# Row tiles 8 to 31 of a decoder layer are transposed by DMA instead of TensorE, and scaled and shifted in place

## The chip, the cores and the metric

One Trainium2 chip, eight cores. Each core runs the same program on one of the eight batch rows; nothing is exchanged between cores. The metric is the device time in microseconds of the slowest core, lower being better. TensorE (PE) multiplies, VectorE (DVE) and ScalarE (ACT) work elementwise, GpSimd (POOL) does some elementwise work and issues the weight loads, SyncE (SP) issues the other DMAs.

## What is computed

One hybrid layer on x of shape (8, 2048, 1024), in the reference's words cut to what matters here:

```python
h = rmsnorm(x, norm1_g) * (1 + sc1) + sh1            # sc, sh: per batch row and channel
proj = h @ w_in                                      # q, k, v, forget gate, conv inputs
mixed = concat(forgetting_attention(q, k, v, logf), bg * causal_dwconv(cg * xin))
x = x + g1 * (mixed @ w_out)
h2 = rmsnorm(x, norm2_g) * (1 + sc2) + sh2
u_gate, u_val = split(causal_dwconv(h2 @ w_up))      # 2 x 2816 channels
return x + g2 * ((silu(u_gate) * u_val) @ w_down)
```

Both norms scale a row (a token) by one number, and the scale and shift that follow are by channel. The matmuls want the channels on the partitions, so every normed row tile must be transposed.

## The kernel before

**Row tiles.** A row tile is 128 tokens by 1024 channels. Tiles 0 to 15 are those of the first norm, 16 to 31 the same tokens for the second norm. For each tile t there are four steps. `ns`: ScalarE sums the squares and makes the reciprocal root (L698 to L703). `xn`: VectorE multiplies the tile by it into `XN[t % 2]`, bf16 (L840); there are two XN buffers. `nb`: TensorE transposes the eight 128x128 blocks into one PSUM bank (L580). `ev`: VectorE evicts them in eight instructions of 128x128 with scale `A1` or `A2` and shift by channel (L861), into `HT` (two buffers of 512 tokens) for the first norm or `H2T` for the second. For tiles 1 and 3 ScalarE evicts instead (`ea`).

**Stages.** The first 100 us bring in weights, the conditioning product and the first four tiles. Then come four blocks (tc 0 to 3) of 512 tokens. The projection of block tc (`v`, `fg`, `qk`, `cx`, `cc`, `cb`, all L556) is merged with the attention of block tc-1 (`s` scores L623, `ex` exponentials on ScalarE L765, `p` values L640, `el` and `em` the division, L777 to L986). Within a stage the projection has 17 groups, numbered by `n`; row tiles of the next block are hung at some of these numbers. Next, the output projection (`oa`, `o`, also L556, residual added by VectorE at L994, stored to `x1d`) of tiles 0 to 11 is merged with the last attention, and row tiles 16 to 23 with it. Then the up projection of the first 1024 tokens (`u`, L657), the down projection of these tokens (`ya`, `yb`, `y`, L674, groups g 0 to 15, evicted by VectorE at L1034 and L1038), with row tiles 24 to 31 in it, and the up and down projection of the second half.

**Order.** `tensor_order` writes TensorE's order by hand, `merge` interleaves two lists by the costs in `cost`, and `build_sequence` gives every unit of every engine a planned time from a running clock `now`. All engines walk the one sorted list `SEQ` and take their own units, in order. So an instruction that waits on an engine holds all that is behind it on this engine. The planned times only set the order.

**Banks.** In the attention stages, scores hold four PSUM banks and the attention sums two; everything else (`v`, `fg`, `qk`, `fin`, `cx`, `cc`, `cb`, and also `nb`) takes turns on banks 6 and 7. A `qk` bank is freed by VectorE's copy `qc` (L903). In the first down projection `y` has six banks and `nb` banks 6 and 7.

**SyncE** loads x tile t+2 when `xn` of t is done (L1168), broadcasts the forget sums inside SBUF (`f3`, L1175), stores the output projection's tiles to `x1d` (L1195), loads X5 (L1191, L1198, L1204, L1213), and in the down projection stores an output tile (L1227), waits until it has landed and reloads `YX` (L1230).

Of the kernel before, what the change touches and what calls it, by code (L numbers as in the profile page):

```python
# [7 lines left out]
BF16 = mybir.dt.bfloat16  # L8
AF = mybir.ActivationFunctionType
ALU = mybir.AluOpType  # L10
# [3 lines left out]
NT = 16  # L14
# [11 lines left out]

    "pe_me", "pe_tr", "pe_v", "pe_fg", "pe_qk", "pe_ss", "pe_cx", "pe_cc", "pe_cb", "pe_md", "pe_g", "pe_s", "pe_a",
    "pe_o", "pe_u", "pe_y",
# [102 lines left out]
def tensor_order():  # L131

    order = []
    for tc in range(4):
        extra = {}
        if tc == 0:
            extra[0] = [("na", 4)]
        if tc < 3:
            for k, n in enumerate((3, 7, 10, 14)):
                t = 4 * (tc + 1) + k  # L140
                extra[n] = [("nb", t)] + ([("na", t + 1)] if t + 1 < NT else [])
        if tc in (1, 2):
            for k, n in enumerate((0, 2, 4, 6, 8, 9, 11, 13)):
                extra[n] = extra.get(n, []) + [("mod", 8 * (tc - 1) + k)]
        if tc == 3:
            extra[1] = [("g1", 0)]
            extra[2] = [("g1", 1)]
            for k, n in enumerate((3, 5, 7, 8, 9, 10, 11, 13)):
                extra[n] = [("fold", k)]
        proj = projection_units(tc, extra)  # L150
        order += merge(proj, attention_units(tc - 1), 1.1) if tc else proj
    outs = []

    def out_tile(t):
        return group(("oa", t)) + group(("o", t))

    outs += group(("oa", 0)) + [("fin", 3, 3)] + group(("o", 0)) + [("x5", 1)] + out_tile(1)
    for t in range(12):
        if t < 8:
            outs.append(("na", 16 + t))  # L160
        if t + 2 < 12:
            outs += out_tile(t + 2)
        if t == 5:
            outs.append(("pre",))
        if t < 8:
            outs.append(("nb", 16 + t))
    order += [("x5", 0)] + merge(outs, attention_units(3), 1.0)
    for hf in range(2):
        for n in range(2 * NJ * hf, 2 * NJ * (hf + 1)):
            order.append(("u", n))  # L170
            if n < 4:
                order += out_tile(12 + n)
            if n in (8, 9):
                order.append(("g2", n - 8))
        order.append(("yx", hf))
        if hf == 0:
            order.append(("edge",))
        order += [("ya", hf, g) for g in range(4)]
        for g in range(16):
            order.append(("yb", hf, g) if g < 4 else ("y", hf, g))  # L180
            if hf == 0 and 3 <= g <= 11:
                if g < 11:
                    order.append(("na", 24 + g - 3))
                if g > 3:
                    order.append(("nb", 24 + g - 4))
    return order


def build_sequence():
# [3 lines left out]
    def put(time, *units):  # L193
        for u in units:
            timed.append((time, len(timed), u))
# [8 lines left out]
    now = 45.0  # L204
    for u in tensor_order():
        if u[0] == "na":
            put(now, ("ns", u[1]))
            put(now + 1.8, ("xn", u[1]))
            continue
        put(now, u)  # L210
        now += cost(u)
# [64 lines left out]

def n_ev(t):

    return 8 * (t // 2 + 1) if t < 4 else 16 + 8 * (t - 3)


def product_done(idx):
# [104 lines left out]
def build_nc():  # L387
# [12 lines left out]
    with (  # L400
# [4 lines left out]
        s = {k: nc.alloc_semaphore(name=k) for k in SEMS}  # L405

        def view(off, shape, dt):
            esz = 2 if dt == BF16 else 4
            nb = int(np.prod(shape[1:])) * esz
            assert off % 4 == 0 and nb % 4 == 0 and off + nb <= ARENA_BYTES, (off, nb)  # L410
            ap = at[0:shape[0], off // 4:(off + nb) // 4]
            if dt != F32:
                ap = ap.bitcast(dt)
            if len(shape) == 3:
                ap = ap.rearrange("p (a b) -> p a b", b=shape[2])
            if len(shape) == 4:
                ap = ap.rearrange("p (a b c) -> p a b c", b=shape[2], c=shape[3])
            return ap
# [47 lines left out]
              view(O_QC, [128, 1024], F32), view(O_RS, [128, 1024], F32)]  # L466


        H2T = [view(O_WIN + c * 4096, [128, 2048], BF16) for c in range(8)]
        AC = [view(O_WIN + 32768 + i * 4096, [128, 1024], F32) for i in range(4)]  # L470
        UPAN = [view(O_SQ, [128, 8, 256], BF16), view(O_SQ + 4096, [128, 8, 256], BF16), view(O_FE, [128, 8, 256], BF16)]
        WDN = view(O_KPAD, [128, NJ, 1024], BF16)
# [39 lines left out]
        def tensor_program(pe):  # L512
# [46 lines left out]
            for u in SEQ:  # L559
# [83 lines left out]
                elif u[0] == "u":  # L643
# [11 lines left out]
                    for t2 in range(2):  # L655
                        for kc in range(8):
                            ins = pe.matmul(P[:, t2 * 512:(t2 + 1) * 512], UPAN[idx % 3][:, kc, gv * 128:(gv + 1) * 128],  # L657
                                            H2T[kc][:, hf * 1024 + t2 * 512:hf * 1024 + (t2 + 1) * 512],
                                            start=kc == 0, stop=kc == 7)
                    ins.then_inc(s["pe_u"], 1)  # L660
                elif u[0] in ("ya", "yb", "y"):
# [138 lines left out]
        def vector_program(dve):  # L800
# [16 lines left out]
            for u in SEQ:  # L817
# [13 lines left out]
                elif u[0] == "xn":  # L831
                    t = u[1]
                    dve.wait_ge(s["a_rstd"], t + 1)
                    if t >= 2:
                        dve.wait_ge(s["pe_tr"], t - 1)
                    if t == 16:
                        dve.wait_ge(s["p_fold"], 8)
                    if t >= 24:
                        dve.wait_ge(s["d_x5%d" % (t % 4)], 16 * (4 + (t - 24) // 4 + 1))
                    dve.tensor_scalar(out=XN[t % 2], in0=tile_of(t), scalar1=RSTD[:, t:t + 1], scalar2=None,  # L840
                                      op0=ALU.mult).then_inc(s["v_xn"], 1)
                elif u[0] == "ev":
                    t = u[1]
                    tc, t4 = divmod(t, 4)
# [2 lines left out]
                    if t == 0:  # L847
                        dve.wait_ge(s["v_me"], 8)
                        dve.wait_ge(s["v_a1"], 1)
                    if t < 16 and t4 == 0 and tc >= 2:  # L850

                        dve.wait_ge(s["pe_qk"], 8 * (tc - 1))
                    if t == 16:
                        dve.wait_ge(s["v_a2"], 1)
                        dve.wait_ge(s["pe_qk"], 32)
                    for c in range(8):
                        if t < 16:
                            dst, a, b = HT[tc % 2][:, c, t4 * 128:(t4 + 1) * 128], A1, MODFM[:, c:c + 1]
                        else:
                            dst, a, b = H2T[c][:, (t - 16) * 128:(t - 15) * 128], A2, MODFM[:, 24 + c:25 + c]  # L860
                        dve.tensor_scalar(out=dst, in0=P[:, c * 128:(c + 1) * 128], scalar1=a[:, c:c + 1], scalar2=b,  # L861
                                          op0=ALU.mult, op1=ALU.add).then_inc(s["v_ev"], 1)
                elif u[0] == "vc":
                    dve.wait_ge(s["pe_v"], N[u])
                    dve.tensor_copy(out=VT3[u[1]][:, :, 0:3:2, :],
# [101 lines left out]
                elif u[0] == "gb":  # L967
# [2 lines left out]
                    dve.wait_ge(s["pe_g"], k + 1)  # L970
                    if k < 2:

                        dve.wait_ge(s["pe_tr"], 16)
                    else:

                        dve.wait_ge(s["pe_a"], len(ITEMS))
# [175 lines left out]
        def sync_program(sp):  # L1152
            def rows(t):
                return slice(t * 128, (t + 1) * 128)
# [5 lines left out]
            for u in SEQ:  # L1160
                if u[0] == "xn" and u[1] + 2 < NT:
# [3 lines left out]
                    if t == 2:  # L1165

                        sp.wait_ge(s["d_wv"], 16)
                    sp.dma_start(out=X[t % 2], in_=Dm["x"][rows(t + 2), :]).then_inc(s["d_x%d" % (t % 2)], 16)  # L1168
                elif u[0] == "f3":

                    tc = u[1]
# [132 lines left out]
```

## Time and profile before

| | |
|---|---|
| median of 3 runs | 976.12 us (975.4 to 976.26) |
| the profiled execution | 973.3 us |
| its span, first to last instruction, slowest core | 971.6 us |
| spans of the eight cores | 967.8 to 971.6 us |
| TensorE busy | 870.9 us (90%) |
| VectorE busy | 578.8 us (60%) |
| ScalarE busy | 464.2 us (48%) |
| GpSimd busy | 182.2 us (19%) |

An engine's busy time is the time in which one of its instructions ran. The idle time in front of an instruction is put down to what ended it (the releaser). Matmuls overlap, so a matmul row's duration includes its drain; the distance to the start of the next is what it costs TensorE.

### The profile page before, as it was taken

To read this page: it belongs to the slowest core of one execution; us is meant where nothing else is said; L and a number is where in the kernel's file an instruction comes from. 1 tells how busy PE (TensorE), PEld (TensorE's weight loads), DVE (VectorE), ACT (ScalarE), POOL (GpSimd) and SP (SyncE) were. 2 spreads that over 40 slices of the span, in tenths; PEclk is the share of its full clock that TensorE was granted. 3 is DMA by queue.
4 is the path that set the end of the run, shared out by engine and by line. 5 is a ranking of instruction groups with operands and counts; after the bars stand their busy time and mean duration, and the time that the engine had idled before them with its cause. 6 is when DMAs were issued, how large, how long until landed. Compare 5 with 4: busy or idle time off the path is not lost.

```text
span 971.6 us, 15201 instructions; the slowest of 8 cores (967.8 to 971.6 us)
## 1 busy us (share of the span) xinstructions
PE 870.9 (90%) x4640; PEld 409.9 (42%) x4640; DVE 578.8 (60%) x886; ACT 464.2 (48%) x686; POOL 182.2 (19%) x218
## 2 busy tenths in 40 slices
PE   1279779798978997989999999999999999999998
PEld 1134334344434443444444444444444444444443
DVE  4547666654554445355357888883855778778422
ACT  2334565577757776778733445452203444434000
POOL 3001133014103621000002233320001332331000
PEclk9999999999999999999999999999999999999999
DMA  9997253352102211733449776752524444341232
GB/s 174 181 202 160 47 113 72 64 98 44 28 18 55 66 44 54 207 110 131 139 133 227 133 128 114 126 89 81 199 101 112 71 68 85 65 68 20 81 136 87
DMA packets 29310, 100.38 MB, mean 103 GB/s; under 512 B 3248, under 2 KB 4528, under 8 KB 28848
## 3 DMA queue, kind: packets, MB, share of 16 engines
q0 software_dynamic: 13968, 47.73, 29.5%
q1 hardware_dynamic: 15264, 51.67, 16.2%
q8 instruction: 41, 0.67, 0.3%
q14 instruction: 37, 0.30, 0.1%
HBM read 129.29 MB, written 16.78 MB: 150 GB/s over the span
## 4 chain that ended last, share of the span: by engine, by line
PE 66%; DVE 11%; issue 8%; DMA 6%; ACT 6%; POOL 1%; DVEq 0%; ACTq 0%; POOLq 0%; SPq 0%
PE ps L657 23%; PE ps L556 17%; PE ps L674 15%; PE ps L623 5%; PE ps L640 5%; DMA arena<-w_v 4%; DVE arena L1004 3%; DVE arena L1007 2%; DVE arena L861 1%; DMA arena<-x 1%; ACT arena L765 1%; DVE arena L903 1%; ACT arena L698 1%; PE ps L580 1%; ACT arena L741 1%
## 5 line engine op out<-in xcount | busy, mean ns | idle before, releaser
L657 PE MATMUL ps<-arena 128*128 128x512 bf16 x1408 | 305.8, 379 | 2.5 <-DVE arena L1007 2.5
L556 PE MATMUL ps<-arena 128*128 128x512 bf16 x1056 | 268.5, 390 | 31.7 <-DVE arena L903 14.5
L657 PEld LDWEIGHTS ps<-arena 128*128 128x128 bf16 x1408 | 137.4, 98 | 169.2 <-issue 4.6
L556 PEld LDWEIGHTS ps<-arena 128*128 128x128 bf16 x1056 | 100.7, 100 | 156.1 <-issue 56.3
L765 ACT ACTIVATE arena<-ps 128x1024 bf16<-128x1024 f32 (+2 forms) x160 | 140.6, 894 | 53.8 <-PE ps L627 33.2
L674 PE MATMUL ps<-arena 128*128 128x512 bf16 x704 | 153.6, 379 | 0.8 <-DVE arena L1007 0.8
L1004 DVE SCALAR_TENSOR_TENSOR arena<-ps,arena 128x1023 f32<-128x1023 f32 x88 | 112.5, 1279 | 61.7 <-POOL arena L1117 32.9
L794 ACT ACTIVATE arena<-ps,arena 128x1024 f32<-128x1024 f32 x88 | 96.0, 1107 | 53.5 <-PE ps L657 53.5
L1007 DVE SCALAR_TENSOR_TENSOR arena<-ps,arena 128x1022 f32<-128x1022 f32 x88 | 112.7, 1281 | 9.2
L674 PEld LDWEIGHTS ps<-arena 128*128 128x128 bf16 x704 | 68.5, 98 | 82.2 <-issue 1.3
L623 PE MATMUL ps<-arena 128*128 128x512 bf16 (+1 forms) x320 | 89.0, 349 | 9.1 <-ACT arena L765 7.9
L640 PE MATMUL ps<-arena 128*128 128x512 bf16 (+1 forms) x320 | 85.3, 349 | 0.0
L798 ACT ACTIVATE arena<-arena 128x1024 f32<-128x1024 f32 x44 | 46.5, 1057 | 75.6 <-DVE arena L1007 74.9
L861 DVE TENSOR_SCALAR arena<-ps,arena 128x128 bf16<-128x128 bf16 x240 | 63.0, 335 | 9.9 <-PE ps L580 9.7
L698 ACT ACTIVATE arena<-arena 128x1024 bf16<-128x1024 f32 x32 | 33.7, 1053 | 66.7 <-DMA arena<-x 34.8
L1045 POOL DMA_DIRECT2D arena<-w_up x44 | 25.0, 569 | 212.4 <-PE ps L657 191.4
L1034 DVE TENSOR_TENSOR arena<-ps,arena 128x512 f32<-128x512 f32 x32 | 22.1, 689 | 69.2 <-PE ps L674 69.1
L1142 POOL TENSOR_TENSOR arena<-arena 128x1024 bf16<-128x1024 f32 x20 | 47.0, 2349 | 77.0 <-DVE arena L1007 77.0
L793 ACT ACTIVATE arena<-ps 128x2 f32<-128x2 f32 x44 | 7.6, 172 | 92.6 <-PE ps L657 92.6
L623 PEld LDWEIGHTS ps<-arena 128*128 128x128 bf16 x320 | 29.9, 98 | 40.6 <-issue 15.5
L640 PEld LDWEIGHTS ps<-arena 128*128 128x128 bf16 x320 | 30.1, 98 | 31.6 <-issue 1.2
L994 DVE TENSOR_TENSOR arena<-ps,arena 128x512 f32<-128x512 f32 x32 | 21.7, 688 | 36.4 <-PE ps L556 33.8
(88 smaller groups left out, 658.7 us busy)
## 6 DMA issues: line engine op xcount, KB each, us to landing
arena<-w_up POOLq DMA_DIRECT2D x44, 512.0 KB, 5.5
arena<-x SPq DMA_DIRECT2D x32, 512.0 KB, 4.8
arena<-w_ada POOLq DMA_DIRECT2D x24, 512.0 KB, 6.9
arena<-x1d SPq DMA_DIRECT2D x24, 512.0 KB, 4.3
x1d<-arena SPq DMA_DIRECT2D x16, 512.0 KB, 3.1
out<-arena SPq DMA_DIRECT2D x16, 512.0 KB, 2.8
arena<-w_down POOLq DMA_DIRECT2D x22, 256.0 KB, 6.9
arena<-w_out SPq DMA_DIRECT2D x8, 512.0 KB, 3.8
```

Source lines behind the costliest of these rows:

```text
L556: ins = pe.matmul(bank(BANK[u]), lhs, rhs, start=kc == 0, stop=kc == 7)
L623: ins = pe.matmul(P[:, off:off + n], KPAD[:, h, kb * 128:(kb + 1) * 128], QPAD[:, h, q0:512], start=True, stop=kind == "f")
L640: ins = pe.matmul(A[:, q0:512], VT[kb][:, h // 2, c0:c0 + 128], PT[i % 3][:, off:off + n], start=kb == 4 * tc, stop=i in GROUP_END and kb ...
L657: ins = pe.matmul(P[:, t2 * 512:(t2 + 1) * 512], UPAN[idx % 3][:, kc, gv * 128:(gv + 1) * 128], H2T[kc][:, hf * 1024 + t2 * 512:hf * 1024 ...
L674: ins = pe.matmul(bank(BANK["y", hf, g]), GT[j][:, t8 * 128:(t8 + 1) * 128], WDN[:, j, nh * 512:(nh + 1) * 512], start=j == 0, stop=j == N ...
L765: act.activation(out=PT[i % 3][:, 0:width], in_=bank(BANK["s", i], 2)[:, 0:width], func=AF.Exp).then_inc(s["a_p"], 1)
L794: act.activation(out=AC[n % 4], in_=P, func=AF.Copy, scale=pk["fcw"][:, 3 * cc + 2:3 * cc + 3]).then_inc(s["a_sc"], 1)
L798: act.activation(out=AC[(2 * idx) % 4], in_=AC[(2 * idx) % 4], func=AF.Silu).then_inc(s["a_silu"], 1)
L861: dve.tensor_scalar(out=dst, in0=P[:, c * 128:(c + 1) * 128], scalar1=a[:, c:c + 1], scalar2=b, op0=ALU.mult, op1=ALU.add).then_inc(s["v_e ...
L1004: dve.scalar_tensor_tensor(out=ac[:, 1:1024], in0=P[:, 0:1023], scalar=pk["fcw"][:, 3 * cc + 1:3 * cc + 2], in1=ac[:, 1:1024], op0=ALU.mul ...
L1007: dve.scalar_tensor_tensor(out=ac[:, 2:1024], in0=P[:, 0:1022], scalar=pk["fcw"][:, 3 * cc:3 * cc + 1], in1=ac[:, 2:1024], op0=ALU.mult, o ...
L1142: pool.tensor_tensor(out=GT[j], in0=AC[(2 * idx) % 4], in1=AC[(2 * idx + 1) % 4], op=ALU.mult).then_inc(s["p_gt"], 1)
```

## The change

Tiles 8 to 31 are no longer transposed on TensorE. SyncE issues, after the norm of the tile, one DMA with `transpose=True` from `XN[t % 2]` into the tile's columns of `HT` or `H2T` (unit `tr`, planned 0.2 us behind `xn`). The norm of tile t+2 waits for this DMA, where it waited for TensorE. Scale and shift are done by VectorE in place in SBUF once for four tiles: eight instructions of 128x512 (units `ev` 11, 15, 19, 23, 27, 31). Tiles 0 to 7 stay as they were.

The places in the order change too. In the stages tc 1 and 2 the norms stand at n = 1, 4, 7, 10 instead of one step behind n = 3, 7, 10, 14, and the group's `ev` at n = 13; tile 8's norm moves from the end of stage 0 to stage 1, and tile 12's from the end of stage 1 to stage 2. In the output stage the norms stay, and `ev` 19 and 23 stand behind steps 5 and 9. In the down projection the norms stay at g = 3 to 10, and `ev` 27 and 31 stand at g = 9 and 13. `H2T` becomes one view of three dimensions at the same place. Eight semaphores `d_t0` to `d_t7` count the transposes.

```diff
@@ tensor_order
-            for k, n in enumerate((3, 7, 10, 14)):
+            for k, n in enumerate((3, 7, 10, 14) if tc == 0 else (1, 4, 7, 10)):
                 t = 4 * (tc + 1) + k
-                extra[n] = [("nb", t)] + ([("na", t + 1)] if t + 1 < NT else [])
+                if tc:
+                    extra[n] = [("na", t)]
+                    extra[13] = [("ev", 4 * tc + 7)]
+                else:
+                    extra[n] = [("nb", t)] + ([("na", t + 1)] if k < 3 else [])
...
-        if t < 8:
-            outs.append(("nb", 16 + t))
+        if t in (5, 9):
+            outs.append(("ev", 19 + t - 5))
...
-            if hf == 0 and 3 <= g <= 11:
-                if g < 11:
-                    order.append(("na", 24 + g - 3))
-                if g > 3:
-                    order.append(("nb", 24 + g - 4))
+            if hf == 0 and 3 <= g <= 10:
+                order.append(("na", 24 + g - 3))
+            if hf == 0 and g in (9, 13):
+                order.append(("ev", 27 + g - 9))
@@ build_sequence
             put(now + 1.8, ("xn", u[1]))
+            if u[1] >= 8:
+                put(now + 2.0, ("tr", u[1]))
@@ n_ev
-    return 8 * (t // 2 + 1) if t < 4 else 16 + 8 * (t - 3)
+    return 8 * (t // 2 + 1) if t < 4 else 16 + 8 * (t - 3) if t < 8 else 48 + 8 * (t // 4 - 1)
@@ views
-        H2T = [view(O_WIN + c * 4096, [128, 2048], BF16) for c in range(8)]
+        H2T = view(O_WIN, [128, 8, 2048], BF16)
@@ vector_program
-                    if t >= 2:
+                    if 2 <= t < 10:
                         dve.wait_ge(s["pe_tr"], t - 1)
+                    if t >= 10:
+                        dve.wait_ge(s["d_t%d" % ((t - 2) % 8)], 16 * ((t - 2) // 8))
...
+                elif u[0] == "ev" and u[1] >= 8:
+                    t = u[1]
+                    for k in range(t - 3, t + 1):
+                        dve.wait_ge(s["d_t%d" % (k % 8)], 16 * (k // 8))
+                    if t == 19:
+                        dve.wait_ge(s["v_a2"], 1)
+                    for c in range(8):
+                        if t < 16:
+                            tile, a, b = HT[t // 4 % 2][:, c, :], A1, MODFM[:, c:c + 1]
+                        else:
+                            tile, a, b = H2T[:, c, (t - 19) * 128:(t - 15) * 128], A2, MODFM[:, 24 + c:25 + c]
+                        dve.tensor_scalar(out=tile, in0=tile, scalar1=a[:, c:c + 1], scalar2=b,
+                                          op0=ALU.mult, op1=ALU.add).then_inc(s["v_ev"], 1)
...
-                        dve.wait_ge(s["pe_tr"], 16)
+                        dve.wait_ge(s["d_t6"], 16)
+                        dve.wait_ge(s["d_t7"], 16)
@@ sync_program
+                elif u[0] == "tr":
+                    t = u[1]
+                    sp.wait_ge(s["v_xn"], t + 1)
+                    if t < 16:
+                        sp.wait_ge(s["pe_qk"], 8 * (t // 4 - 1))
+                        dst = HT[t // 4 % 2][:, :, t % 4 * 128:(t % 4 + 1) * 128]
+                    else:
+                        sp.wait_ge(s["pe_qk"], 32)
+                        dst = H2T[:, :, (t - 16) * 128:(t - 15) * 128]
+                    sp.dma_start(out=dst, in_=XN[t % 2], transpose=True).then_inc(s["d_t%d" % (t % 8)], 16)
```

## Rows read from the trace of the kernel before

**Rows 1.** The page: the span, and the busy time of each engine.
```profile
span 971.6 us, 15201 instructions; the slowest of 8 cores (967.8 to 971.6 us)
...
PE 870.9 (90%) x4640; PEld 409.9 (42%) x4640; DVE 578.8 (60%) x886; ACT 464.2 (48%) x686; POOL 182.2 (19%) x218
```

**Rows 2.** Windows: busy time per engine, TensorE's clock, DMA share, GB/s.
```profile
102.00:375.00 273.00, 237.01 (x1450) 115.07 (x1449) 147.93 (x301) 184.09 (x282) 71.13 (x59) 0.97 0.27 58
375.00:484.00 109.00, 101.46 (x552) 48.37 (x551) 49.63 (x116) 83.02 (x116) 1.66 (x3) 0.98 0.46 141
650.00:735.00 85.00, 82.09 (x428) 38.89 (x427) 48.76 (x109) 16.56 (x36) 1.71 (x5) 1.00 0.34 112
```

**Rows 3.** VectorE by form: count | busy us, mean ns | idle before, releasers.
```profile
L861 DVE TENSOR_SCALAR arena<-ps,arena 128x128 bf16<-128x128 bf16 x240 | 63.0, 335 | 9.9 <-PE ps L580 9.7 <-DVE arena L825 0.2
...
L840 DVE TENSOR_SCALAR arena<-arena 128x1024 bf16<-128x1024 f32 x32 | 24.1, 754 | 30.7 <-ACT arena L703 30.5
...
L920 DVE COPY arena<-arena 32x512 bf16<-32x512 bf16 x32 | 8.9, 279 | 0.5
L949 DVE TENSOR_SCALAR arena<-arena 128x512 f32<-128x512 f32 x16 | 7.9, 493 | 3.1 <-DVE arena L941 3.0
```

**Rows 4.** TensorE's timeline, first down projection: start, length, line, [idle before <-releaser].
```profile
676.84 0.61 PE L580 MATMUL ps<-arena 128*128 128x128 bf16 x8 [1.07 <-DVE arena L840]
...
684.03 0.61 PE L580 MATMUL ps<-arena 128*128 128x128 bf16 x8 [1.83 <-DVE arena L840]
...
710.01 0.61 PE L580 MATMUL ps<-arena 128*128 128x128 bf16 x8
710.46 4.91 PE L674 MATMUL ps<-arena 128*128 128x512 bf16 x22
715.21 0.61 PE L580 MATMUL ps<-arena 128*128 128x128 bf16 x8
...
734.65 10.52 PE L657 MATMUL ps<-arena 128*128 128x512 bf16 x48
```

**Rows 5.** What L580 waited for (us, times), and TensorE's timeline at a stage's end.
```profile
  DVE arena L903: 3.6, 4
```
```profile
275.20 2.53 PE L556 MATMUL ps<-arena 128*128 128x512 bf16 x8 [2.54 <-DVE arena L903]
```

**Rows 6.** VectorE's timeline at the end of stage tc 2.
```profile
264.55 0.69 DVE L903 COPY arena<-ps 128x512 f32<-128x512 f32 x1 [1.18 <-PE ps L556]
...
269.43 2.11 DVE L861 TENSOR_SCALAR arena<-ps,arena 128x128 bf16<-128x128 bf16 x8 [0.87 <-PE ps L580]
...
274.36 0.69 DVE L903 COPY arena<-ps 128x512 f32<-128x512 f32 x1
```

**Rows 7.** ScalarE's timeline at the end of stage tc 1.
```profile
182.74 1.06 ACT L698 ACTIVATE arena<-arena 128x1024 bf16<-128x1024 f32 x1 [0.97 <-DVE arena L986]
```

**Rows 8.** Waits in 375 to 478 us: us in total, times, longest.
```profile
PE ps L623 <- ACT arena L765: 6.8, 6, 2.8
```

**Rows 9.** VectorE's timeline: the first and last of eight norms of the output stage, its end.
```profile
398.23 0.75 DVE L840 TENSOR_SCALAR arena<-arena 128x1024 bf16<-128x1024 f32 x1 [2.17 <-ACT arena L703]
...
464.06 0.75 DVE L840 TENSOR_SCALAR arena<-arena 128x1024 bf16<-128x1024 f32 x1
...
480.27 0.69 DVE L994 TENSOR_TENSOR arena<-ps,arena 128x512 f32<-128x512 f32 x1 [3.36 <-PE ps L556]
483.73 0.69 DVE L994 TENSOR_TENSOR arena<-ps,arena 128x512 f32<-128x512 f32 x1 [2.76 <-PE ps L556]
```

**Rows 10.** DMA: a queue's packets, MB, share; then issues: KB, us to landing.
```profile
q1 hardware_dynamic: 15264, 51.67, 16.2%
...
arena<-arena SPq DMA_DIRECT2D x8, 128.0 KB, 2.5
```

**Rows 11.** SyncE's timeline in the first down projection.
```profile
681.44 0.32 SPq L1230 DMA_DIRECT2D arena<-x1d  x1
681.91 2.32 SPq L1213 DMA_DIRECT2D arena<-x1d  x2
```

More of the change, by code:

```diff
@@ L208, in build_sequence @@
             put(now + 1.8, ("xn", u[1]))
+            if u[1] >= 8:
+                put(now + 2.0, ("tr", u[1]))
+            continue
+        if u[0] == "ev":
+            put(now, u)
             continue
@@ L657, in tensor_program @@
                             ins = pe.matmul(P[:, t2 * 512:(t2 + 1) * 512], UPAN[idx % 3][:, kc, gv * 128:(gv + 1) * 128],
-                                            H2T[kc][:, hf * 1024 + t2 * 512:hf * 1024 + (t2 + 1) * 512],
+                                            H2T[:, kc, hf * 1024 + t2 * 512:hf * 1024 + (t2 + 1) * 512],
                                             start=kc == 0, stop=kc == 7)
@@ L849, in vector_program @@
                         dve.wait_ge(s["v_a1"], 1)
[L850 to L855, printed above, removed]
-                    for c in range(8):
[L857 to L862, printed above, removed]
+                    for c in range(8):
+                        dve.tensor_scalar(out=HT[tc % 2][:, c, t4 * 128:(t4 + 1) * 128], in0=P[:, c * 128:(c + 1) * 128],
+                                          scalar1=A1[:, c:c + 1], scalar2=MODFM[:, c:c + 1], op0=ALU.mult,
+                                          op1=ALU.add).then_inc(s["v_ev"], 1)
                 elif u[0] == "vc":
```

2 rows, old and new, of the table SEMS are left out of this document.

## The prediction

> **What bounds the kernel now.** The page comes first: TensorE is busy 870.9 of 971.6 us [rows 1], so the question at every edit is whether it takes time or a wait off TensorE. The windows then cut out the three stretches that the edit touches [rows 2]. In the projections of the second to fourth block of 512 tokens with the attention of the block before (102 to 375 us) TensorE is busy 237.0 of 273; in the output projection with the last attention (375 to 484) 101.5 of 109, with ScalarE at 83.0; in the first down projection (650 to 735) 82.1 of 85. TensorE is the bound in all three, barely contested in the last, and in the first with 36 us of small waits. DMA is at 27%, 46% and 34% there, VectorE at about a half. What to see in these rows: work taken off TensorE should be worth nearly its length, and a DMA has room, if its latency is covered.
>
> **What one row tile costs TensorE.** In the timeline of the down projection [rows 4] the eight transposes of a tile start at 710.01 and the next y matmul at 710.46: 0.45 us, not the 0.61 us of the row, which counts the drain. 24 tiles (8 to 31) lose their transposes: 24 x 0.45 = **10.8 us**. The same view shows two waits just ahead of transposes, 1.07 and 1.83 us, for the norm at L840. It was late because VectorE, in order, stood before the x1d load of a y tile. After the change TensorE doesn't read XN there, and six y banks hold five matmul groups of 4.75 us (710.46 to the next transposes at 715.21) between it and VectorE: both waits go, **2.9 us**. I take nothing off for a wait behind them, since VectorE is busy only 48.8 of 85 us in that stretch.
>
> **Waits of the projection stages.** Four transposes there waited 3.6 us in all for L903, the copy that frees one of the two small banks [rows 5]. The next user of the bank may inherit such a wait, so it is worth 0 to 3.6 us; I take **1.8**. Beyond it, each tile's evictions hold VectorE 2.11 us, and what is queued behind them shows at the end of a stage [rows 6]: the evictions start at 269.43, then come the attention product, the q product and the copies of its rows, and the copy L903 at 274.36 whose bank TensorE has awaited for 2.54 us (275.20) [rows 5]. With the evictions gone from there, up to 2.1 us of it goes, in this stage and in the one before. Against it stands the new group of tile 15 (and 11), three places earlier, ahead of the copy at 264.55, where VectorE was idle 1.18 us.
>
> What does a group cost? Eight instructions of 128x512 bf16 in place in SBUF, a form the trace lacks. Bounds by instruction: 279 ns for a 32x512 bf16 copy, 493 ns for a 128x512 f32 scaling in SBUF [rows 3]. The nearer in kind is between them; the norm L840 does 1024 columns in 754 ns, so 512 should take about half, and I take 0.3 us, 2.4 us a group (2.2 to 3.9). It delays the copy at 264.55 by 2.4 - 1.2 = 1.2 us and saves 2.1 us five places later. At the end of the first of these stages a ScalarE norm pass of 1.06 us and its three small followers (182.74 on) [rows 7] leave the critical tail as well, since tile 12's norm moves from there to the next stage; it then costs the same ScalarE and VectorE time among attention work, which hides it. Both tails together: 0 to 4 us, I take **1.5**. VectorE as a whole drops from 24 x 2.11 = 50.6 us to 6 x 2.4 = 14.4 us of this work; as it isn't the bound, that is worth nothing beyond what was just counted.
>
> **Output stage.** The 3.6 us of eight tiles are in the 10.8. Here TensorE waits 6.8 us for the softmax exponentials L765 [rows 8], so shorter TensorE work can turn into that wait; at 83.0 us of 109 ScalarE can still take a stage of 105. I leave the 3.6 whole, with 0 as its low end. The group of tile 23 is put behind the last output tile's matmuls in the order, but VectorE needs nothing of those for it: it may start when the sum at 480.27 is done (480.96) and ends 2.4 us later at 483.4, ahead of the sum at 483.73 [rows 9]. VectorE was idle 2.76 us just there. So the first up projection at 484.3 isn't held. Without that cover it would be 2.4 us.
>
> **The transposes as DMAs.** 24 of them, 256 KB each, SBUF to SBUF, on SyncE's queue. None is in the trace. From below: SyncE's SBUF-to-SBUF copy of 128 KB lands 2.5 us after issue. From above: the destination is in runs of 128 elements, 256 bytes, 1024 runs. SyncE's queue has 15264 packets in 16.2% of 16 engines' span [rows 10], 0.162 x 971.6 x 16 / 15264 = 165 ns a packet; at that price each, over 16 engines, 1024/16 x 165 ns = 10.6 us. The nearest row is the SBUF-to-SBUF copy; twice its bytes and at most twice its time give **5 us**, an estimate, which I take.
>
> Is it covered? The norm of tile t+2 waits for the transpose of tile t, because XN has two buffers. In the output stage the eight norms run from 398.23 to 464.06 [rows 9], 9.4 us apart, so 19 us lie between. In the projection stages three stages of 17 groups take 273 us [rows 2], 5.4 us a group; with a norm every third group that is 32 us. From the norm of tile 23 (464.06) to its group (480.96) there are 16 us. There 5 us is nothing; 10 us is still covered when transposes overlap.
>
> The tight place is the down projection. Norms come every 4.75 us. SyncE, which must wait until the output tile before has landed, reloads YX at 681.44; the x1d load for tile 28 goes out at 681.91, and the transpose of tile 24 is behind it, at about 682.4 [rows 11]. The second half's first up matmul starts at 734.65 now [rows 4] and at 734.65 - 8 x 0.45 - 2.9 = 728.2 after. If the eight go strictly one after another in s us each, the last lands at 682.4 + 8s and its group ends 2.4 us on: covered up to s = 5.4 us. If two overlap, a latency up to twice that is covered. On SyncE the transposes also stand ahead of output stores and YX loads; the store is not urgent, and VectorE's lag before a late YX load is taken by the six banks. In the output stage they stand ahead of the x1d stores, and the X5 load for four tiles later hangs on those: some 15 us of slack. No cost for these.
>
> The Trainium skill (VectorE: DVE Perf Modes, The three transpose paths and Rules for kernel authors) gives 1309 ns for a 128x128 bf16 block by DMA and 390 ns on TensorE, and advises TensorE where PSUM will do. The trace has 0.45/8 = 0.056 us a block on TensorE, far from that second figure, so its first need not be additive either; if it were, a row tile would take eight times 1309 ns, 10.5 us, and the first rival below would hold. The skill (Advanced Engine Details and Errata, X-Bar Transpose) also says that transposes run as fast as ordinary DMAs, by which this forecast would hold; no run here shows either yet.
>
> **Sum.** 10.8 + 2.9 + 1.8 + 1.5 = 17.0 us, less 0.5 us for groups that catch a VectorE copy: **16.5 us**. The profiled execution took 973.3 us around its span of 971.6, so 956.8 on its own terms. The median of the runs is 976.12, 2.8 us above the profiled one; 976.1 - 16.5 = **959.6**. The ends within this case: 10.8 us less the 3.6 of the output stage, plus nothing, is 7.2 (969); 10.8 + 2.9 + 3.6 + 4 = 21.3 (955).
>
> **Rivals.**
> 1. *The transposes queue up (slower).* If they run one at a time, the down projection decides. Its loss is 8s - 43.4 us; at s = 7.5 it equals the gain of 16.5, and that is the turning point. At 10.6 us (the upper bound) it is 41 us, and the output stage, where they go out every 9 us from 399 on, loses about 5: 976 + 46 - 16.5 = **1006**. For it: 256-byte runs, and the output stores and x1d loads on the same queue. Against: that bound charges a small packet like one of 3.4 KB. Chance 0.17.
> 2. *TensorE's time is inherited.* In the two stages with attention TensorE's shorter work turns into waits for ScalarE and for the two small banks, and the 2.4 us group lands on the copy of the first q panel in full. Only the down projection pays, 3.6 + 2.9, and a little of the rest: 8 us, **968**. For it: 6.8 us of waits for L765, 3.6 for L903. Against: TensorE is at 87% and 93% there. Chance 0.13.
> 3. *VectorE's relief is worth more.* 36 us less of VectorE work clears other waits for L903 and the in-order delay of small copies behind eight evictions: 25 us, **951**. For it: 36 us of idle TensorE in the first stretch, most of it of this kind. Against: the long ones stand at stage ends, and are counted. Chance 0.10.
>
> The forecast has 0.60. Anything within 0.2%, about 2 us, can't be told from no change here. The range 949 to 974 holds the forecast and rivals 2 and 3, nearly all of 0.83. Faster by over 0.2%: 0.60 + 0.10 + 0.13, less 0.03 for milder queueing that eats the gain: 0.79. Within 0.2%: 0.04. Slower: 0.17.
>
> **What would show it.** TensorE's timeline of the down projection has one unbroken stretch from about 652 to 728 on, without L580; if rival 1 holds, a long wait stands ahead of the first up matmul of the second half, and VectorE's norms wait for DMA. Landing time of the transposes: about 5 us, and under 7.5 where they follow each other. The group instruction at about 0.3 us. Waits for L903 at the ends of the second and third projection stages: shorter than 2.5 us. TensorE busy about 11 us less. DMA share higher by 24 x 5 us. What would make it wrong: transposes above 7.5 us one after another; or a SyncE issue so long that stores and loads behind it come late.

## The result, and the profile after

The changed kernel takes 969.1 us (median of 4 runs, 968.5 to 969.4), the one before 976.0: the ratio is 0.9924, interval 0.9910 to 0.9939. It is 7 us faster, where 16.5 were forecast. The direction and the range held; the size was missed by more than half. In some executions of every version the cores of one die run at a lower granted clock and take some per cent longer; all medians and ratios here leave those executions out.

The page of the changed kernel answers to [rows 1] and [rows 10]:

```profile
span 967.2 us, 14697 instructions; the slowest of 8 cores (962.2 to 967.2 us)
...
PE 866.4 (90%) x4448; PEld 401.0 (41%) x4448; DVE 543.8 (56%) x742; ACT 464.6 (48%) x686; POOL 181.1 (19%) x218
...
q1 hardware_dynamic: 40608, 57.96, 21.1%
```

In its view of DMAs the transposes are one row, whose last number is the median us from issue to landing:

```profile
arena<-arena SPq DMA_TRANSPOSE x24, 5.5
```

TensorE has 192 instructions less, but only 4.5 us less busy time, where 10.8 should have gone. The mean granted clock, the share of full speed that the chip allows TensorE, says why in part: it was 0.986 on the profiled core before and is 0.980 now. The transposes land 5.5 us after issue in the median (2.8 to 11.5), near the 5 us of the forecast. VectorE by form and TensorE's timeline of the changed kernel answer to [rows 3] and [rows 4]:

```profile
L865 DVE TENSOR_SCALAR arena<-arena 128x512 bf16<-128x512 bf16 x48 | 16.1, 407 | 1.9 <-DMA arena<-arena 1.9
```
```profile
654.66 76.14 PE L683 MATMUL ps<-arena 128*128 128x512 bf16 x352
730.64 14.62 PE L666 MATMUL ps<-arena 128*128 128x512 bf16 x67
```

The down projection has one unbroken stretch. It took 82.8 us on the profiled core (651.86 to 734.65) and takes 76.0 now.

To see where the rest went, the kernel is cut at its own marks: the first eviction of a v product in each block, the first up matmul, the first down matmul. This table has the medians over the eight cores of the profiled execution, in us. The last column runs from the third block's end to the first up matmul: the fourth block's projection and the output stage.

| stretch | second block | third block | down projection | fourth block and output |
|---|---|---|---|---|
| before | 80.4 | 88.9 | 82.8 | 202.3 |
| changed | 81.7 | 91.4 | 76.0 | 201.3 |

So the down projection gave 6.8 us. The two projection stages with DMA transposes, where 3.6 us of transposes and 3.3 of waits were to be gained, less 0.5, lost 1.3 and 2.5. The output stage gave 1.0 of its 3.6. Behind it, the up projection is untouched and yet took 1.4 us more on the profiled core (654.66 - 485.68 = 169.0, for 167.5 before), 1.7 in the median. The profiled execution of the kernel before was a quick one of its kind (973.3 us): the two profiled executions are 4.3 us apart, and the stages add up to about that, not to 7.

The shortfall of the output stage and the slower up projection have one cause. The timelines of TensorE and VectorE at the end of the changed kernel's output stage, to be held against [rows 9]:

```profile
485.68 5.06 PE L666 MATMUL ps<-arena 128*128 128x512 bf16 x16 [2.77 <-DVE arena L865]
```
```profile
482.15 0.69 DVE L1011 TENSOR_TENSOR arena<-ps,arena 128x512 f32<-128x512 f32 x1 [3.19 <-PE ps L565]
482.76 2.66 DVE L865 TENSOR_SCALAR arena<-arena 128x512 bf16<-128x512 bf16 x8
```

The group of tile 23 began behind the last residual sum, not in the idle time ahead of it. TensorE waited 2.77 us for it, and behind the wait the sixteen matmuls took 5.06 us where the same sixteen take 3.62 at the full clock: another 1.44.

In the projection stages the long waits look like this. A k panel is one of four groups of 128 k channels; each is normed by a logarithm and an exponential on ScalarE (L750, L752) and two products on GpSimd (L1096). TensorE, VectorE and ScalarE of the changed kernel, third block:

```profile
226.93 0.54 PE L608 MATMUL ps<-arena 128*128 128x1 bf16 x16 [2.59 <-DVE arena L919]
...
229.28 1.86 PE L565 MATMUL ps<-arena 128*128 128x512 bf16 x4 [1.40 <-ACT arena L750]
```
```profile
226.09 0.69 DVE L919 COPY arena<-ps 128x512 f32<-128x512 f32 x1 [3.38 <-POOL arena L1096]
```
```profile
219.96 1.05 ACT L707 ACTIVATE arena<-arena 128x1024 bf16<-128x1024 f32 x1
...
221.78 0.69 ACT L750 ACTIVATE arena<-ps,arena 128x512 f32<-128x512 f32 x1
```

Read from below: ScalarE does the norm pass of tile 14 (219.96 to 221.78) and only then the logarithm L750 of a k panel. GpSimd's two products L1096 wait for it, VectorE's copy L919 waits for GpSimd, because there are only two buffers QC that it can write to, and TensorE waits for the bank that L919 frees. Then four matmuls take 1.86 us, where four of this form at the full clock take 1.02. In the kernel before ScalarE had the two in the other order:

```profile
219.38 0.69 ACT L741 ACTIVATE arena<-ps,arena 128x512 f32<-128x512 f32 x1 [0.30 <-PE ps L591]
...
221.22 1.04 ACT L698 ACTIVATE arena<-arena 128x1024 bf16<-128x1024 f32 x1
```

The norm stands at n = 7 in both. What moved it is the planner: a transposing unit has a planned cost of 0.6 us, and without it the planned times and the merge with the attention change for every engine.

The second block has the like at the forget gate. ScalarE, then TensorE of the changed kernel:

```profile
121.55 1.06 ACT L707 ACTIVATE arena<-arena 128x1024 bf16<-128x1024 f32 x1
...
123.44 0.69 ACT L729 ACTIVATE arena<-ps,arena 128x512 f32<-128x512 f32 x1
```
```profile
124.27 1.86 PE L565 MATMUL ps<-arena 128*128 128x512 bf16 x4 [3.33 <-ACT arena L729]
```

Here the norm pass of tile 9 stands ahead of the exponential L729 that frees the forget gate's bank.

### The profile page after: what moved, and what is told of

It reads as the page before. It is cut to its first block, busy times and chain, and to the rows that moved or that the text cites. A ratio compares the mean times of both kernels' runs of the same rounds, so it can differ in the third digit from the quotient of the medians.

```text
span 967.2 us, 14697 instructions; the slowest of 8 cores (962.2 to 967.2 us)
## 1 busy us (share of the span) xinstructions
PE 866.4 (90%) x4448; PEld 401.0 (41%) x4448; DVE 543.8 (56%) x742; ACT 464.6 (48%) x686; POOL 181.1 (19%) x218
## 4 chain that ended last, share of the span: by engine, by line
PE 66%; DVE 11%; issue 9%; DMA 6%; ACT 6%; POOL 1%; DVEq 0%; ACTq 0%; POOLq 0%; SPq 0%
PE ps L666 23%; PE ps L565 16%; PE ps L683 16%; PE ps L632 5%; PE ps L649 4%; DMA arena<-w_v 4%; DVE arena L1021 3%; DMA arena<-x 2%; DVE arena L1024 2%; ACT arena L774 2%; DVE arena L919 1%; ACT arena L707 1%; DVE arena L931 1%; DVE arena L876 1%; ACT arena L750 1%
## 5 line engine op out<-in xcount | busy, mean ns | idle before, releaser
L851 DVE TENSOR_SCALAR arena<-arena 128x1024 bf16<-128x1024 f32 x32 | 24.1, 752 | 66.9 <-ACT arena L712 49.9
L1159 POOL TENSOR_TENSOR arena<-arena 128x1024 bf16<-128x1024 f32 x20 | 47.0, 2351 | 77.5 <-DVE arena L1024 77.5
```

The lines of the kernel that those rows point to most:

```text
L1159: pool.tensor_tensor(out=GT[j], in0=AC[(2 * idx) % 4], in1=AC[(2 * idx + 1) % 4], op=ALU.mult).then_inc(s["p_gt"], 1)
```

## The experiments

Ratios are to the kernel before on the same chip. Each group of runs had its own job, and runs of different jobs are compared by ratio.

### Only the down projection (e1)

The kernel before, `tr` and grouped `ev` for tiles 24 to 31 alone.

```diff
+            if u[1] >= 24:
+                put(now + 2.0, ("tr", u[1]))
```

> The kernel before, with only tiles 24 to 31 (those of the first down projection) transposed by DMA; all other tiles stay on TensorE. Theory: the down projection pays in full (8 x 0.45 us of transposes and 2.9 us of waits), and everything that fell short lies elsewhere. Expected: 6.5 us below the kernel before, 969.5 us, that is, all of the change's gain in a third of its tiles. Rival (DMA contention is spread over everything and the gain elsewhere is merely small): 3 to 5 us below.

Measured: 969.1 us, ratio 0.9924 (0.9910 to 0.9938), the same as the whole change, with a down projection of 76.0 us. A third of the tiles brings all of its gain; the other sixteen together come out at nothing.

### The group of tile 23 earlier (e2, again as e9)

```diff
-        if t in (5, 9):
-            outs.append(("ev", 19 + t - 5))
+        if t in (5, 8):
+            outs.append(("ev", 19 if t == 5 else 23))
```

> The changed kernel, with the group of tile 23 one output tile earlier in VectorE's order (behind step 8, not 9). Theory: in the changed kernel it stood behind the last residual sum, began at 482.76 and held the first up projection for 2.77 us, after which the first group of it ran at half clock (5.06 us for 3.62). Expected: 2.77 + 1.44 = 4.2 us below the changed kernel, 965 us, and the first up matmul unheld. Rival (something else holds the up projection as well, or the lower clock comes anyway): 0 to 1.5 us.

Measured: 964.35 us, ratio 0.9882 (0.9864 to 0.9899). The first up matmul isn't held, and runs at the full clock:

```profile
485.72 3.62 PE L666 MATMUL ps<-arena 128*128 128x512 bf16 x16
```

The fourth block with the output stage fell to 198.1 to 198.8 us on the eight cores, and the up projection is back at 167.5. The step that failed is shown: one place in VectorE's order cost 2.7 us ahead of the up projection and 1.7 in it, 4.4 by the medians of the stages. With it the fourth block and output stage are 3.7 us shorter than before, so the 3.6 us of the eight tiles there do come.

> The changed kernel with group 23 early, once more, so that the three runs beside it are compared with it on the same chip. Expected: 964 us, 11 to 12 below the kernel before.

Measured: 964.5 us, 0.9901 (0.9881 to 0.9922), some 10 us below the kernel before. By it the slowest core of this version is 2 us worse in one job than in the other, with second blocks from 78.7 to 82.2 us from core to core. This is the noise in which the projection stages must be read.

### Tiles 16 to 31 only (e5)

The projection stages as in the kernel before, with group 23 early.

> Tiles 16 to 31 only by DMA, with the group of tile 23 early; the projection stages as in the kernel before. Theory: the projection stages gave nothing, all of the gain is the output stage (3.6) and the down projection (6.8): 10.4 us below the kernel before, 965.8, within 1.5 us of the run with group 23 early (964.35). Rival (the projection stages do gain): 2 to 4 us above that run.

Measured: 962.9 us, 0.9860 (0.9830 to 0.9890), second and third block at 80.6 and 88.9. As expected or better: DMA transposes of tiles 8 to 15 brought nothing as they were placed. By the medians they lost 2 to 4 us against e2 and e9, though the interval overlaps those of both.

### The places of the norms (e3, e4, e7, e12)

On the changed kernel, the norms at the places of the kernel before (e3), or clear of the forget gate and the k panels (e4):

```diff
-            for k, n in enumerate((3, 7, 10, 14) if tc == 0 else (1, 4, 7, 10)):
+            for k, n in enumerate((3, 7, 10, 14) if tc == 0 else (0, 2, 9, 11)):
```

> The changed kernel, with the norms of tiles 8 to 15 back at the places of the kernel before (n = 14 of the stage before, then 3, 7, 10); the transposes by DMA and the groups at n = 13 stay. Theory A (the norm of tile 9 directly behind the forget gate's matmul puts ScalarE's 1.85 us norm pass ahead of the exponential that frees a small bank, 3.33 us of wait and half clock behind it): the second block gains some 4 to 6 us, but the norms of tiles 8 and 12 come back to the stage ends and take about 2 each. Expected: 2 to 4 us below the changed kernel, 966. Theory B (the projection stages lose because VectorE's group and the DMAs are in the way, not through the norms' places): within 1 us of the changed kernel.

> The changed kernel, with the norms of tiles 8 to 15 at n = 0, 2, 9 and 11, so that none stands among the forget gate and the k panels (n = 4 to 8). Theory A (norms there delay the exponential of the forget gate and the chain of the k panels on ScalarE, VectorE and GpSimd, each of which frees one of two banks): 5 to 8 us below the changed kernel, 962. Theory B (the place of the norms doesn't matter): within 1 us.

Measured: e3 971.4 us, 0.9950 (0.9936 to 0.9964); e4 970.1, 0.9942 (0.9928 to 0.9956). Neither is faster than the changed kernel (0.9924, 0.9910 to 0.9939); by their medians they are some 2 us slower. Theory A as stated missed twice, and so did B, for the blocks do move: e3 has 84.3 and 89.5 us in the second and third, e4 77.4 and 96.0. Avoiding the panels takes 4 us off one block and adds 5 to the next, although no norm stands near the waits there: on the profiled core VectorE's copy then waits 2.65 and 4.11 us for GpSimd, and in one of the two places an exponential stands ahead of L750 on ScalarE.

> The changed kernel with group 23 early, norms at n = 0, 2, 9, 11 in the second projection stage and at 0, 3, 7, 10 in the third. Theory: the place of the norms decides block by block; in the run that avoided the k panels the second block took about 77 us for 81.7 and the third 96 for 91. With the first kept and the second undone: 4 us below the run with group 23 early, 960.5. Rival (the block times move with the clock by chance, not with the places): within 1 us of it.

Measured: 964.8 us, 0.9879 (0.9853 to 0.9906): the second block 76.3, the third 91.6, and on two cores about 96 at a clock of 0.91. By blocks it is half as expected, by the slowest core nothing is left.

> As the run with idle transposes, with the norms of the second projection stage at n = 0, 2, 9, 11 (the third stays at 1, 4, 7, 10). Theory (that placing took 4 us off the second block in two runs, and the third block then suffered for its own places alone): 3 us below the run with idle transposes, 956.5. Rival (what the second block gains, the third gives back, whatever its places): 959.5.

Measured: 0.9871 (0.9857 to 0.9885), no gain; the second block took 82.5 us, not 76. The same places that had helped it in e4 and e7 no longer do once the order around them is shifted. A place for a norm isn't good or bad by itself.

### TensorE's work put back (e6, e10, e11, e13, e14)

On top of e2 a unit `dm` at n = 3, 7, 10, 14 of the second and third stage, planned at 0.6 us like the old transposes. It takes one of the two small banks in turn and transposes a constant into it eight times (e6, e13), sixteen times (e11) or not at all (e10, e14). Nothing reads the result.

```diff
+            for n in (3, 7, 10, 14):
+                extra[n] = [("dm", tc, n)] + extra.get(n, [])
...
+                elif u[0] == "dm":
+                    freed(u)
+                    P = bank(BANK[u]).bitcast(BF16)
+                    for c in range(8):
+                        pe.transpose(P[:, c * 128:(c + 1) * 128], IDENT, IDENT)
```

> The changed kernel with group 23 early, and on TensorE, at n = 3, 7, 10, 14 of the second and third projection stage, eight transposes of a constant into a small PSUM bank that nothing reads: TensorE's work and bank turns of the transposes are back, the evictions are not. Theory (there TensorE waits for the chain of the k and q panels anyway, so its transposes filled waits): within 1 us of the run with group 23 early, or faster, if the filled waits keep the clock up. Rival (TensorE's time was worth its length there): 3.6 us slower than it.

> As the run with idle transposes, but without the matmuls: at n = 3, 7, 10, 14 a bank is still taken in turn and waited for, and nothing is written to it. It tells apart what the idle transposes did. Theory B (the turns of the two small banks: the transposes shifted which panel waits for which eviction): as fast as the run with idle transposes, 959.5, or 1 to 2 us faster. Theory W (the work itself keeps the waits short and the clock up): 964, like the run without them.

> As the run with idle transposes, with 16 in place of 8 at each place, 3.6 us more of TensorE work in the two stages. Theory (TensorE waits there for panels): at most 1.5 us slower than with 8, 960.5. Rival (TensorE's work is worth its length): 3.6 us slower, 963.

> The run with idle transposes once more, beside the run with the bank turns only. Theory B (the turn is all of it): 0.983 to 0.987 of the kernel before, equal to the turns-only run within 0.2%. Theory W (the work adds something by keeping the clock up): 2 to 4 us faster than turns only.

> The run with bank turns only once more, on the same chip as the run with idle transposes. Theory B: the same time. Theory W: 2 to 4 us slower than it.

| run | TensorE work added | ratio | interval | second, third block us |
|---|---|---|---|---|
| e6 | 8 x 8 transposes | 0.9829 | 0.9809 to 0.9849 | 79.6, 88.3 |
| e13 | the same | 0.9856 | 0.9841 to 0.9871 | 80.6, 88.5 |
| e10 | none | 0.9870 | 0.9851 to 0.9888 | 79.3, 88.8 |
| e14 | none | 0.9859 | 0.9845 to 0.9872 | 80.0, 88.5 |
| e11 | 8 x 16 | 0.9868 | 0.9854 to 0.9882 | 81.5, 89.7 |

Putting TensorE's work back makes the kernel faster than e2, and it is not the work that does it: with none of it the time is the same (e13 and e14, one chip, 0.9856 and 0.9859). Sixteen, which is 7.2 us more TensorE work than none, show no cost against e10 in the time of the kernel; in the two blocks they cost 3.1 us of the 7.2 by the medians. In e11 TensorE idles 13.8 and 8.7 us in the two blocks (median core), in e9 15.5 and 12.1. So the 3.6 us of transposes that the change removed in these stages were free within the noise: TensorE waited there anyway. The kernels e5, with the transposes and evictions of tiles 8 to 15 in place, and e14, without, come out alike too: 0.9860 and 0.9859.

### Which of these units count (e15, e17)

```diff
-            for n in (3, 7, 10, 14):
+            for n in (3, 7):
```

> Bank turns only at n = 3 and 7, ahead of and among the forget gate and the k panels, none at 10 and 14. Theory (the wait for the forget gate's exponential, 3.3 us without turns and 2.5 with, and those for the k panels' copies are what the turns shorten): as fast as all four turns, 0.986. Rival (the turn at 14, among the q panels at the stage's end, matters as much): 1.5 to 2 us slower than all four.

> A bank turn at n = 7 only. With turns at 3 and 7 the kernel took 0.9806 of the one before; all four gave 0.986, none 0.988 to 0.990. Theory (parity: each turn shifts every later group by one bank, so an odd number leaves the q panels of the stage's end on the other banks): slower than 3 and 7, by 3 to 6 us, about as without turns. Rival (only the turn among the k panels counts): the same 0.981.

Measured: e15 954.7 us, **0.9806** (0.9792 to 0.9819), better than either theory; e17 957.9, 0.9829 (0.9810 to 0.9848), between its two. Third block: 84.2 us in e15 and 87.8 in e17, for 91.4 in e9 and 88.9 before; the second block is 79.7 and 77.5. The parity theory fell: one unit is not as slow as none.

I had called the unit a bank turn. The program's own table of banks says otherwise. From the forget gate to the end of the third block, e9 and e15 give every product the same bank. What differs is the order, of which ScalarE's timeline in e15 is the witness:

```profile
215.36 0.69 ACT L759 ACTIVATE arena<-ps,arena 128x512 f32<-128x512 f32 x1 [0.32 <-PE ps L609]
...
217.20 1.04 ACT L716 ACTIVATE arena<-arena 128x1024 bf16<-128x1024 f32 x1
```

The logarithm of the k panel is ahead of the norm pass again, as in the kernel before. TensorE's waits there are 0.59 and 0.74 us, for 2.59 and 1.40 in the changed kernel:

```profile
220.88 0.54 PE L617 MATMUL ps<-arena 128*128 128x1 bf16 x16 [0.59 <-DVE arena L928]
222.61 1.02 PE L572 MATMUL ps<-arena 128*128 128x512 bf16 x4 [0.74 <-ACT arena L759]
```

This order isn't all of e15's gain. By the programs' sequences the same two stand that way round in e10, e14 and e17, whose third blocks took 88.8, 88.5 and 87.8 us, with 1.35 to 1.9 us of wait at the first of the two places. So it accounts for at most some 3 of the 7 us between e9 and e15; what gave e15 the rest in this block is open.

The cleanest comparison is e17 against e9: over the whole program every product has the same bank in both, and the second block took 77.5 us for 81.7. ScalarE and TensorE of e17, to be held against the changed kernel's lines at the forget gate:

```profile
120.47 0.69 ACT L738 ACTIVATE arena<-ps,arena 128x512 f32<-128x512 f32 x1
...
121.88 1.04 ACT L716 ACTIVATE arena<-arena 128x1024 bf16<-128x1024 f32 x1
```
```profile
121.30 1.02 PE L572 MATMUL ps<-arena 128*128 128x512 bf16 x4 [0.59 <-ACT arena L738]
```

The exponential is ahead of the norm pass of tile 9. All eight cores of e9 wait 3.33 us here, and those of e17 0.59. Worked out from the programs, without a run: with a planned cost of 0 for the unit, e15 and e17 have the order of e9, unit for unit. So it is the 0.6 us of planned time that moves the order.

### A lighter chain of the k panels (e8, e16, e18)

The second of a k panel's two products goes to VectorE:

```diff
+                elif u[0] == "km":
+                    h = 2 * (n - 4) + 1
+                    dve.tensor_tensor(out=KPAD[rows, h, tc * 512:(tc + 1) * 512], in0=QC[k % 2][rows, :],
+                                      in1=RS[k % 2][rows, :], op=ALU.mult).then_inc(s["v_km"], 1)
```

> The changed kernel with group 23 early, and of the two products of each k panel (2.6 us on GpSimd) the second is done by VectorE (about 0.7 us) beside the first. Theory (the k panels' chain through ScalarE and GpSimd holds the copy L919 and so TensorE; the waits of 3.4 us of VectorE for GpSimd are it): the waits for GpSimd vanish and the second to fourth block gain 2 to 3 us each, 4 to 8 us in all, 958. Rival (the chain is ScalarE's and the banks' alone): within 1.5 us of the run with group 23 early.

> Bank turns at all four places, and the second product of each k panel on VectorE. With turns the k panels' chain through GpSimd should be what is left: the fourth block took 2 to 4 us less with the split (194 to 196 for 198.5). Theory: 3 us faster than turns only, 0.983. Rival (in the second block it costs what it saves in the fourth): the same as turns only.

> Bank turns at n = 3 and 7 and the second product of each k panel on VectorE: the two best edits together. If they add (the split gave 3.6 us on top of four turns): 0.977 of the kernel before, 951.5 us. Rival (both shorten the same chain): 0.980, 955.

Measured: e8 962.2 us, 0.9866 (0.9836 to 0.9896); e16 956.5, 0.9823 (0.9810 to 0.9837); e18 956.0, 0.9803 (0.9788 to 0.9818). In e8 VectorE's waits for these products are nearly gone; the waits of the two kernels in 100 to 380 us, e2 first:

```profile
DVE arena L919 <- POOL arena L1096: 16.5, 4, 4.9
```
```profile
DVE arena L924 <- POOL arena L1108: 2.6, 2, 1.3
```

Yet e8 isn't clearly faster than e2; on top of four units the split gave 3.5 us (e16 against e14, one chip), on top of two nothing (e18 against e15). The fourth block gains from it, the second doesn't. For e18 the rival's number holds, but not as one chain that both shorten: against e15 its fourth block and output stage took 195.1 us for 198.0, and the stages ahead gave most of that back.

The fastest versions, e15 and e18, are some 2% faster than the kernel before (0.9806 and 0.9803) and by these ratios 1.2% faster than the changed one.

## Why the prediction was right and wrong

**Right: the transposes as DMAs.** 5.5 us to landing for 5 forecast, and hidden. Rival 1 did not come. In the down projection VectorE's norms did wait 16.9 us for transposes, up to 7.04 us at once; the six banks took it, and the last group ended at 726.5, ahead of the first up matmul at 730.64. The upper bound of 10.6 us was far off because it charged 165 ns a packet. The queue gained 25344 packets and (0.211 x 967.2 - 0.162 x 971.6) x 16 = 747 us of engine time, about 29 ns each, so a transpose is some 1056 x 29 / 16 = 1.9 us of the engines. The 10.5 us by the table of the Trainium skill (VectorE: DVE Perf Modes, The three transpose paths), added up block by block, doesn't fit: eight blocks together land in 5.5 us. The statement of the Trainium skill that transposes run as fast as ordinary DMAs (Advanced Engine Details and Errata, X-Bar Transpose) fits one row of the changed kernel and not another: its 128 KB copies inside SBUF land in 3.2 us and the 256 KB of a transpose in 5.5, but x1d tiles of 512 KB in 5.4.

**Right: the down projection**, 6.5 us forecast, 6.8 measured, twice (change and e1).

**Wrong: "Output stage", the group of tile 23.** "It may start when the sum at 480.27 is done" put it ahead of the last residual sum. In the merged order the last attention units come between the last output tile and the group, so `now` had moved past the sum's planned time. The 2.4 us "without that cover" were named and not taken; they were 2.77, and half clock behind them added 1.44, which the sum had no term for. e2 took both away, and the 3.6 us of the eight tiles then came.

**Wrong: "Waits of the projection stages", and the share of the 10.8 us there.** The sum had 3.6 us of transposes, 1.8 of bank waits and 1.5 at the ends, less 0.5: some 6.4 us in all. Measured were -1.3 and -2.5. Two steps failed. TensorE's time there was taken to be worth its length, and it is worth nothing that can be told from noise (e5, e10, e13, e14). And leaving a unit out of the order was priced at its own time only, while the planned times of all others moved with it, putting a norm pass ahead of the forget gate's exponential in the second block and ahead of a k panel's logarithm in the third. The waits at the stage ends, which the forecast had looked at, did shorten: on the profiled core from 3.59 and 2.54 us before to 2.00 and 2.00. The new ones in mid-stage, 3.33 and 2.59 us in the second block and 2.59 and 1.40 in the third, outweighed them. Rival 2 named the first step ("TensorE's time is inherited") but only as a gain of zero; the loss had no case. Its 968 us is near the measured 969.1 by luck: it, too, had no wait ahead of the up projection and no slower blocks.

**Mis-sized: the group instruction**, 0.3 us forecast, 0.33 from one start to the next (2.66 for eight). It made no difference. VectorE's relief, 35 us (578.8 to 543.8), shows no gain of its own, as forecast.

**Open.** The unit `dm` does two things: it waits for a bank, and it moves the plan by 0.6 us. That the second is what counts follows from equal banks and unequal orders, in the third block for e15 and in both blocks for e17; a unit with the wait and a planned cost of zero wasn't run. In the second block of e15 the banks differ too, and there the cause isn't separated. Why the third block of e15 is 4 us shorter than those of e10, e14 and e17, which have the logarithm ahead of the norm too, isn't known. Nor is it known why the second and third block react oppositely to the same places.

## What to carry to other kernels

Before pricing work removed from the busiest engine, ask in which stage it also waits: in the down projection each transpose was worth its 56 ns, in the projection stages eight per place cost nothing that could be measured, and sixteen less than half their time. Where one list orders all engines by planned times, removing an entry is an edit to every engine's order: print the old and new order of each engine and look at what now stands ahead of the links of the binding chain. And place a grouped operation by what is ahead of it in its engine's final order, not by the unit it was written behind.

## What the runs showed of the hardware

TensorE's clock turned small waits into larger ones. The mean granted clock of the second block differed from core to core in one and the same program, and its length went with it: before, 78.4 us at 1.00, 80.3 at 0.96, 82.3 at 0.94. Slower matmuls followed waits (2.77 us, then 5.06 for 3.62; 2.59 and 1.40, then 1.86 for 1.02), but not each time: behind the same wait of 3.33 us at the forget gate four matmuls took 1.86 us on the profiled core of the changed kernel and 1.02 on core 2 of e9. A wait of 2.77 us so cost 4.2, and since the metric is the slowest of eight cores, it shows the unluckiest one.

A transposing DMA takes SyncE 1.2 us to issue, and up to 3.98 us in the down projection; a plain one takes 0.33. In the changed kernel other transfers landed later: the median of w_ada went from 6.9 to 8.7 us, of x1d from 4.3 to 5.4, of w_up from 5.5 to 6.4. That the transposes slow them isn't shown, for w_up is loaded mostly in stretches without any, and w_ada took 8.0 us in e1, which has none near it.
